# A gated recurrence's projections taken by head set, with three decay levels between them

## What was changed

Chunks now come in the order f of set 0 (two chunks), q of set 0, f of set 1, q of set 1. Set 1's raw gates and soft parts lie in `raw_gate[1]` and `soft[1]`, halves of `expo[0]` and buffer 5, so that the levels of set 0 can use `expo` and `zed` meanwhile. Levels 0, 1 and 2 of set 0 stand behind set 1's second f chunk, first q chunk and second q chunk; the rest of the table is spread anew. TensorE waits for all the Silu outputs ahead of the first v chunk; set 1's lie in banks 0 and 1.

```diff
-        column_chunks("hgrn_f", t["hgrn_w_in_2"][0], 1024, 4)
-        column_chunks("hgrn_q", t["hgrn_w_in_2"][0], 0, 4)
+        for w in range(2):
+            column_chunks(f"hgrn_f{w}", t["hgrn_w_in_2"][0], 1024 + 512 * w, 2)
+            column_chunks(f"hgrn_q{w}", t["hgrn_w_in_2"][0], 512 * w, 2)
...
+        raw_gate, soft = [expo[0], half(5, 0)], [zed[0], half(5, 1)]
...
@@ TensorE
+            half_columns("hgrn_f0", 0, 1)
+            for q in range(2):
+                half_columns("hgrn_q0", 4, q)
+            for q in range(2):
+                half_columns("hgrn_f1", 2, q)
+            decay_levels(1, HGRN_EARLY[0])
+            pe.wait_ge(s["f_out"], 2)
+            for q in range(2):
+                half_columns("hgrn_q1", 0, q)
+                decay_levels(1, HGRN_EARLY[1 + q])
             pe.wait_ge(s["f_out"], 4)
+            pe.wait_ge(s["qk_out"], 8)
...
@@ ScalarE
+            def forget(w, q):
+                n, cs = first[f"hgrn_f{w}"] + q, slice(512 * q, 512 * q + 512)
                 act.wait_ge(s["w_done"], n + 1)
+                a.activation(raw_gate[w][:, cs], bank(2 * w + q), ACT.Copy)
+                a.activation(k4[w][:, 2 * q : 2 * q + 2, :].rearrange("p h n -> p (h n)"), bank(2 * w + q), ACT.Sigmoid, scale=-1.0).then_inc(s["k_sig"], 1)
+                a.activation(soft[w][:, cs], bank(2 * w + q), ACT.Abs).then_inc(s["f_out"], 1)
+
+            def first_tail(w):
+                act.wait_ge(s["f_out"], 2 * w + 2)
+                a.activation(soft[w], soft[w], ACT.Exp, scale=-1.0).then_inc(s["tail_exp"], 1)
+                act.wait_ge(s["tail_exp"], 2 * w + 1)
+                a.activation(soft[w], soft[w], ACT.Ln, bias=1.0).then_inc(s["tail_done"], 1)
+
+            def second_tail(w):
+                act.wait_ge(s["gap_done"], w + 1)
+                a.activation(soft[w], g4[w].rearrange("p h n -> p (h n)"), ACT.Abs).then_inc(s["gap_abs"], 1)
+                act.wait_ge(s["gap_abs"], w + 1)
+                a.activation(soft[w], soft[w], ACT.Exp, scale=-1.0).then_inc(s["tail_exp"], 1)
+                act.wait_ge(s["tail_exp"], 2 * w + 2)
+                a.activation(soft[w], soft[w], ACT.Ln, bias=1.0).then_inc(s["tail_done"], 1)
+
+            def queries(w):
+                act.wait_ge(s["w_done"], first[f"hgrn_q{w}"] + 2)
+                for q in range(2):
+                    a.activation(q4[w][:, 2 * q : 2 * q + 2, :].rearrange("p h n -> p (h n)"), bank((4, 0)[w] + q), ACT.Silu).then_inc(s["qk_out"], 1)
+
+            for q in range(2):
+                ahead(first["hgrn_f0"] + q)
+                forget(0, q)
+            ahead(first["hgrn_q0"])
+            first_tail(0)
+            ahead(first["hgrn_q0"] + 1)
+            second_tail(0)
+            queries(0)
+            ahead(first["hgrn_f1"])
+            forget(1, 0)
+            ahead(first["hgrn_f1"] + 1)
+            decay_levels(1, HGRN_EARLY[0], 1.0)
+            forget(1, 1)
+            first_tail(1)
+            ahead(first["hgrn_q1"])
+            decay_levels(1, HGRN_EARLY[1], 1.0)
+            second_tail(1)
+            ahead(first["hgrn_q1"] + 1)
+            decay_levels(1, HGRN_EARLY[2], 1.0)
+            queries(1)
...
             act.wait_ge(s["w_done"], first["hgrn_v"] + 4)
+            act.wait_ge(s["summed"], 2)
...
@@ VectorE
+            ahead(first["hgrn_q0"])
+            gap(0)
+            ahead(first["hgrn_q0"] + 1)
             sum_gates(0)
             dve.wait_ge(s["att_zeroed"], 2)
+            dve.wait_ge(s["qk_out"], 6)
+            for q in range(2):
+                ahead(first["hgrn_f1"] + q)
+            decay_levels(1, HGRN_EARLY[0])
+            ahead(first["hgrn_q1"])
+            gap(1)
+            decay_levels(1, HGRN_EARLY[1])
+            ahead(first["hgrn_q1"] + 1)
+            sum_gates(1)
+            decay_levels(1, HGRN_EARLY[2])
             dve.wait_ge(s["qk_out"], 8)
...
-HGRN_LEVELS = [{1: [], 2: []},
-               {1: [0], 2: []},
-               {1: [1, 2], 2: []},
-               {1: [3, 4, 5], 2: []},
-               {1: [6, 7, 8], 2: [0]},
-               {1: [], 2: [1, 2]},
+HGRN_EARLY = [[0], [1], [2]]
+HGRN_LEVELS = [{1: [3, 4], 2: []},
+               {1: [5, 6], 2: []},
+               {1: [7, 8], 2: []},
+               {1: [], 2: [0, 1]},
+               {1: [], 2: [2]},
                {1: [], 2: [3, 4]},
-               {1: [], 2: [5, 6, 7, 8]}]
+               {1: [], 2: [5, 6]},
+               {1: [], 2: [7, 8]}]
```

More of the change, by code:

```diff
@@ L983, in _, with half_columns @@
             ple(0, T_X6)
-            turn_to_columns(T_X7, first["hgrn_f"], bank(0))
-            for q in range(1, 4):
-                n = first["hgrn_f"] + q
+            turn_to_columns(T_X7, first["hgrn_f0"], bank(0))
+            def half_columns(name, b, q):
+                n = first[name] + q
                 take(n)
[L990 to L994, removed]
+                columns(weights(n, KD, FG), bank(b + q)).then_inc(s["w_done"], 1)
+            half_columns("hgrn_f0", 0, 1)
[8 more added lines that the diff above has]
+                decay_levels(1, HGRN_EARLY[1 + q])
             pe.wait_ge(s["f_out"], 4)
+            pe.wait_ge(s["qk_out"], 8)
             for q in range(4):
@@ L1368, in _ @@
             turned(T_X7)
[L1369 to L1372, removed]
+            ahead(first["hgrn_f0"] - 1)
+            def forget(w, q):
+                n, cs = first[f"hgrn_f{w}"] + q, slice(512 * q, 512 * q + 512)
                 act.wait_ge(s["w_done"], n + 1)
[L1374 to L1399, removed]
@@ L1400, in _ @@
-            act.wait_ge(s["w_done"], first["hgrn_q"] + 4)
-            for q in range(4):
-                a.activation(q4[q // 2][:, 2 * (q % 2) : 2 * (q % 2) + 2, :].rearrange("p h n -> p (h n)"), bank(4 + q), ACT.Silu).then_inc(s["qk_out"], 1)
+                a.activation(raw_gate[w][:, cs], bank(2 * w + q), ACT.Copy)
+                a.activation(k4[w][:, 2 * q : 2 * q + 2, :].rearrange("p h n -> p (h n)"), bank(2 * w + q), ACT.Sigmoid, scale=-1.0).then_inc(s["k_sig"], 1)
+                a.activation(soft[w][:, cs], bank(2 * w + q), ACT.Abs).then_inc(s["f_out"], 1)
@@ L1968, in _ @@
             output_operand(T_X7)
-            ahead(first["hgrn_f"] - 1)
-            for q in range(4):
-                ahead(first["hgrn_f"] + q)
+            ahead(first["hgrn_f0"] - 1)
             def per_head(col, w):
@@ L1976, in _ @@
             heads4 = lambda ap: ap.rearrange("p (h n) -> p h n", h=4)
[L1977 to L1985, removed]
@@ L1986, in _, with gap @@
-            for w in range(2):
+            def gap(w):
+                dve.wait_ge(s["tail_done"], 2 + 2 * w)
+                step(v.scalar_tensor_tensor(soft[w], raw_gate[w], 0.0, soft[w], ALU.min, ALU.subtract))
+                v.tensor_tensor(g4[w], heads4(soft[w]), per_head(ga, w), ALU.add).then_inc(s["gap_done"], 1)
+                dve.wait_ge(s["k_sig"], 2 + 2 * w)
                 v.tensor_tensor(k4[w], k4[w], per_head(one, w), ALU.mult)
-            ahead(first["hgrn_q"] + 3)
-            step(v.memset(rot4[:, 0, :], 1.0))
@@ L1990, in sum_gates @@
             def sum_gates(w):
-                dve.wait_ge(s["tail_done"], 4 + w)
-                step(v.scalar_tensor_tensor(zed[w], g4[w].rearrange("p h n -> p (h n)"), 0.0, zed[w], ALU.max, ALU.add))
-                step(v.tensor_tensor(heads4(zed[w]), heads4(zed[w]), per_head(a1, w), ALU.add))
+                dve.wait_ge(s["tail_done"], 3 + 2 * w)
+                step(v.scalar_tensor_tensor(soft[w], g4[w].rearrange("p h n -> p (h n)"), 0.0, soft[w], ALU.max, ALU.add))
+                step(v.tensor_tensor(heads4(soft[w]), heads4(soft[w]), per_head(a1, w), ALU.add))
@@ L1994, in sum_gates @@
                 for h in range(4):
-                    last = v.tensor_tensor_scan(g4[w][:, h, :], rot4[:, 0, :], zed[w][:, 256 * h : 256 * h + 256], 0.0, ALU.mult, ALU.add)
+                    last = v.tensor_tensor_scan(g4[w][:, h, :], rot4[:, 0, :], soft[w][:, 256 * h : 256 * h + 256], 0.0, ALU.mult, ALU.add)
                 step(last)
                 v.tensor_scalar(negref[:, w, :, :], g4[w][:, :, 63:192:64], -1.0, None, ALU.mult).then_inc(s["summed"], 1)
+            for q in range(2):
+                ahead(first["hgrn_f0"] + q)
@@ L1999, in _ @@
+            step(v.memset(rot4[:, 0, :], 1.0))
+            ahead(first["hgrn_q0"])
+            gap(0)
+            ahead(first["hgrn_q0"] + 1)
             sum_gates(0)
             dve.wait_ge(s["att_zeroed"], 2)
+            dve.wait_ge(s["qk_out"], 6)
+            for q in range(2):
+                ahead(first["hgrn_f1"] + q)
[4 more added lines that the diff above has]
+            ahead(first["hgrn_q1"] + 1)
@@ L2005, in _ @@
                     decay_levels(c, HGRN_LEVELS[q][c])
-                if q == 1:
-                    sum_gates(1)
             for q in range(4):
```

## What the kernel has to compute

```python
proj = x @ w_in                       # 1024 -> q | f | v | gate, 1024 columns each
q = silu(proj[q]);  f = proj[f];  v = proj[v];  gate = proj[gate]
log_f = logaddexp(log(lb), log1p(-lb) + log_sigmoid(f))
k = (1 - lb) * sigmoid(-f)
# per chunk of 64 tokens, G = cumsum(log_f):
A[t, s] = sum_d q[t, d] * k[s, d] * exp(G[t, d] - G[s, d])      # s <= t
o = (q * exp(G)) @ state + A @ v
state = exp(G_last) * state + (k * exp(G_last - G)).T @ v
o = rms_norm(o, out_norm) * silu(gate)
return o @ w_o
```

## Where the time went without the edit

| | |
|---|---|
| median of 3 runs | 1478.94 us |
| profiled execution, its span | 1475.3 us |
| TensorE matmul busy | 91% of the span |
| VectorE, ScalarE busy | 60%, 42% |
| mean granted TensorE clock | 0.948 |
| HGRN2 layer's projections and levels | about 1056 to 1192 us |
| 1064 to 1105 us | TensorE busy 41.0, ScalarE 33.9, VectorE 25.7 us |
| 1105 to 1137 us | TensorE busy 26.8, ScalarE 19.0, VectorE 29.5 us; granted clock 0.79 |
| ScalarE's exponentials of set 0's level 0 | 1110.04 to 1112.39 |
| of level 1 | 1114.19 to 1118.01 |
| of level 2 | 1118.01, 1.04 us |
| table load ahead of the Sigmoid of the layer before, at 1040.71 | 1.28 us |

### Its profile

One profiled execution on the slowest core, in us unless ns is written; L12 is line 12 of the kernel. 1 busy time (PEld: TensorE's weight loads), 2 busy tenths in 40 slices (PEclk: granted clock), 3 DMA queues, 4 the chain that ended last, 5 costly groups with the idle time before them and its releaser, 6 DMA issues.

```text
span 1475.3 us, 20245 instructions
## 1 busy us (share of the span) xinstructions
PE 1338.9 (91%) x8207; PEld 1204.2 (82%) x8207; DVE 880.9 (60%) x1200; ACT 625.0 (42%) x740; POOL 79.3 (5%) x198
## 2 busy tenths in 40 slices
PE   6978899998998799998878999997998987999997
PEld 5867799997987699997766899996897877999975
DVE  5575755557476755556655645456568867544464
ACT  5354344442543344443342443433586442434342
POOL 2440000000000000000230000000000000000000
PEclk9989999997999899999899899998998998999998
DMA  7311466544441456553332556553653215555531
GB/s 257 123 58 40 161 188 193 189 151 126 168 171 57 146 187 192 189 178 107 136 115 93 171 172 198 185 186 114 214 172 115 88 37 171 189 184 195 173 139 57
DMA packets 128734, 220.69 MB, mean 150 GB/s; under 512 B 6905, under 2 KB 97041, under 8 KB 128673
## 3 DMA queue, kind: packets, MB, share of 16 engines
q1 hardware_dynamic: 125648, 209.83, 43.1%
q0 software_dynamic: 3024, 10.01, 2.3%
HBM read 218.77 MB, written 1.05 MB: 149 GB/s over the span
## 4 chain that ended last, share of the span: by engine, by line
PE 77%; DVE 14%; ACT 6%; issue 1%; DMA 1%; SPq 0%; DVEq 0%; ACTq 0%
PE ps L504 18%; PE ps L505 17%; PE ps L506 17%; PE ps L527 16%; DVE wlo L1444 2%; PE ps L779 2%; ACT whi L1033 1%; DVE y L1483 1%; DVE y L1515 1%; PE ps L595 1%; DVE stats L1486 1%; PE ps L610 1%; DVE x L1518 1%; ACT buf L1134 1%; PE ps L747 1%
## 5 line engine op out<-in xcount | busy, mean ns | idle before, releaser
L504 PE MATMUL ps<-xh,whi 128*128 128x256 f32 x1400 | 399.5, 285 | 6.1 <-ACT buf L1343 2.4
L505 PE MATMUL ps<-xh,wlo 128*128 128x256 f32 x1400 | 398.9, 285 | 0.0
L506 PE MATMUL ps<-xl,whi 128*128 128x256 f32 x1400 | 398.8, 285 | 0.0
L504 PEld LDWEIGHTS ps<-xh,whi 128*128 128x128 f32 x1400 | 271.4, 194 | 9.4 <-issue 5.0
L505 PEld LDWEIGHTS ps<-xh,wlo 128*128 128x128 f32 x1400 | 271.4, 194 | 1.8
L506 PEld LDWEIGHTS ps<-xl,whi 128*128 128x128 f32 x1400 | 271.4, 194 | 0.0
L1444 DVE TENSOR_TENSOR wlo<-raw,whi 128x2048 fp32r<-128x2048 f32 (+3 forms) x81 | 180.9, 2247 | 96.6 <-ACT whi L1033 96.5
L1638 DVE TENSOR_TENSOR wlo<-raw,whi 128x2048 fp32r<-128x2048 f32 x60 | 137.5, 2292 | 134.9 <-ACT whi L1113 134.9
L1033 ACT ACTIVATE whi<-raw 128x2048 fp32r<-128x2048 f32 (+3 forms) x81 | 151.3, 1872 | 113.6 <-PE ps L527 92.9
L1601 DVE TENSOR_TENSOR wlo<-raw,whi 128x2048 fp32r<-128x2048 f32 x60 | 137.5, 2292 | 88.0 <-ACT whi L1077 88.0
L504 PE MATMUL ps<-whi,hh 128*128 128x512 f32 x432 | 168.7, 391 | 0.0
(11 more groups left out here) (312 smaller groups left out, 1427.4 us busy)
## 6 DMA issues: line engine op xcount, KB each, us to landing
raw<-in_ffn_w_in SPq DMA_DIRECT2D x44, 1024.0 KB, 5.1
raw<-in_mlp_w_up SPq DMA_DIRECT2D x32, 1024.0 KB, 5.7
raw<-in_mlp_w_down SPq DMA_DIRECT2D x32, 1024.0 KB, 4.9
raw<-in_ffn_w_down SPq DMA_DIRECT2D x22, 1024.0 KB, 4.9
raw<-in_hgrn_w_in SPq DMA_DIRECT2D x16, 1024.0 KB, 5.3
raw<-in_b_w_in SPq DMA_DIRECT2D x12, 1024.0 KB, 5.2
raw<-in_a_w_in SPq DMA_DIRECT2D x8, 1024.0 KB, 5.6
raw<-in_ple_w_gate SPq DMA_DIRECT2D x8, 1024.0 KB, 5.0
```

The costliest lines, as they stand in the source:

```text
L504: mm(o, a[0], b[0], start=start, stop=False)
L505: mm(o, a[1], b[0], start=False, stop=False)
L506: return mm(o, a[0], b[1], start=False, stop=stop)
```

## On the chip

Slower: a run takes 0.63% more time than it did.

The changed kernel takes 1485.54 us (median of 6 runs, 1483.97 to 1492.01) against 1479.3 us of the kernel before, timed beside it. The ratio is 1.0063, 95% interval 1.0044 to 1.0082, so it is slower by 6.5 to 12 us; one of the six runs of the kernel before took 2220.03 us and is left out of the ratio. The medians by themselves are 6.2 us apart. The profiled execution took 1492.01 us, span 1490.2: 5.0 us of its 14.9 us over the span of before lie ahead of the HGRN2 stage, in code that is the same in both, so the stage is compared by its own length.

The account below looks back on a forecast made before the run. TensorE was taken to bound the stage, its gate preparation chained through ScalarE; nine more table loads and early levels put TensorE 12.5 us behind, steadier levels return about 4, so 1487 us, slower by 8, range 1480 to 1494.

Parts of the forecast that it names:

- nearly full: ScalarE in the gate preparation before the change: already almost without idle time from 1059.15 to 1105.13.
- Nine more loads, fourteen up to set 1's Silu: ScalarE's function order in the new kernel: fourteen table loads where there were five, nine more at 1.28 us, 11.5 us.
- done with set 1's Silu: End of ScalarE's work ahead of the v chunks: with added loads and levels, less vanished waits, about 1118.
- the some 6 us of waits that were to go: ScalarE's stretch ahead of the v chunks: some 6 us of its waits go, subtracted from added loads and levels.
- about 7, 6 and 3 us at levels 0, 1 and 2: TensorE's waits in the new order: about 7 us for level 0, 6 for level 1, 3 for level 2.
- VectorE's gate sums: TensorE's wait at level 2 in the new order: about 3 us, behind these sums.
- The eight chunks and three levels: TensorE's work ahead of the first v chunk: f and q chunks and levels 0 to 2 behind it at 1126.
- three v chunks: TensorE after the early levels: 5.5 us each, reaching 1143 where it was at 1130, 12.5 us behind.
- The steadier levels: Levels after the first three v chunks: steadier in the new order, giving back about 4 us.
- The strongest other way: Rival for the stage: waits overlap better, old losses vanish whole without price in front, about 1466 us; faster given 7%.
- the old losses: TensorE's waits and slow stretches behind the first v chunks and at set 1's level 0, some 14 us, the change's target.
- slow matmuls behind each wait: TensorE at levels 0, 1 and 2 in the new order: repeats slow matmuls after each wait; no separate size given.

## Looking back

### Why the prediction was right

The main cause of the loss is that the new order makes ScalarE change its function table nine times more, at 1.283 us each, in a stretch where TensorE waits for what ScalarE hands over, directly or through VectorE. TensorE's waits in the HGRN2 stage (from the layer's first transposes to the first product with v behind the levels) rose from 8.3 to 17.8 us, and the stage grew by 9.03 us (141.28 to 150.31). With Copy in place of Sigmoid, Ln and Silu, so that all loads but one are gone, both orders wait 7.7 us, and the new order's stage is 2.3 us longer than the old one's: 6.7 of the 9.03 us go with the loads. With nine more loads and nine activations of one column, which force them, the old order's stage grows to 152.07 us, with 18.0 us of waits.

Point by point:

- ScalarE was held to be nearly full before the change. In the 46.0 us from its first row on an f product to the end of the Silu rows it had been idle for 8.4, mostly in the first half. The runs agree on what that means: nine loads and nine tiny activations put into the old order, 13.3 us of ScalarE's time, made the stage 10.8 us longer.
- Nine more loads, fourteen up to set 1's Silu, were counted from the order of the functions. The trace has 15 with the Exp behind it, against six, and ScalarE's busy time in the stage grew by 12.1 us, from 88.1 to 100.2.
- ScalarE was to be done with set 1's Silu 67 us into the stage (1118 on the clock of before). It was done at 71.1 us. The term that missed is the some 6 us of waits that were to go: its idle time fell from 8.4 to 5.5 us, and 2.38 of these stand ahead of the Silu itself, for TensorE's last q chunk. The Silu itself held nothing up, as TensorE waited until 72.6 us for level 2's operand.
- TensorE was to wait about 7, 6 and 3 us at levels 0, 1 and 2 of the first head set. It waited 7.47, 6.60 and 2.64 us. The third was put down to VectorE's gate sums. That holds with the loads in: set 1's sums end at 1127.3 and level 2's operand follows at once, but the sums had themselves been waiting for ScalarE, and without the loads the wait at level 2 is gone.
- The eight chunks and three levels were to be done 75 us into the stage (1126 on the clock of before); it was 76.05. From there three v chunks were to take 5.5 us each. They took 6.86, 5.58 and 5.58 us, the first at a reduced clock, which puts the new kernel 14.7 us behind (76.05 + 18.02 - 79.33, where the old one has the same work done); forecast 12.5. The steadier levels gave back the other 5.7, forecast 4. That these two misses nearly cancel is luck.
- The strongest other way, overlap good enough that the old losses vanish at no price, did not come about. From the first v chunk on 14.3 us of the old losses did vanish, but 23.3 us were paid ahead of it. (Its time was given as 1466 us; 1478.94 less some 14 is 1465.)
- The predicted time was 1487 us. The median was 1485.54 us; over the kernel before that is 6.2 us by the medians and 9.3 by the ratio of 1.0063, where 8 were forecast. The forecast had slow matmuls behind each wait, but no term for how much they differ from one kernel or execution to the next: stage less waits lies between 130.1 and 134.9 us in eight kernels with the same matmuls. So a hit within 2 us owes something to chance.

The Trainium skill, page "ScalarE: Activation LUTs", section "What ACT_TABLE_LOAD costs", gives about 1283 ns for the load and 1380 ns more for a drain, 2.66 us for a switch. The trace agrees on the load (1283 ns mean) and shows no such drain in this stretch: one activation ends at 1081.67, the load starts at 1081.69, the next activation at 1082.98. By that figure nine switches would cost ScalarE 24 us, an estimate from the page; it was 12.1 us busier. The same page of the Trainium skill, section "Table sets: the hidden batching unit", advises to batch calls by set, which is what the old order did and the new one undid. That section also tells of a set that holds both Exp and Ln, so that one load serves both; in this stretch of the trace a load stands between every Exp and Ln, in either direction.

Two things remain open. Whether a better order of ScalarE's functions would make the early levels pay was only touched: with set 1's second Sigmoid ahead of level 0's exponentials, which saves two loads, the first v chunk came 2.84 us sooner, but the rest of the stage took 2.69 us longer, at a mean granted clock of 0.94 against 0.98. And the 2.3 us by which the new order without loads is longer than the old one without loads (4.1 us by the ratios of all runs) are not waits. TensorE was busy for 129.95 and 127.52 us with the same matmuls, so they go with the granted clock, but which of its drops belongs to the order and which to chance, single profiles don't tell.

### What to carry to other kernels

Before interleaving two halves of a computation, write down the functions of ScalarE in the new order and count the changes of table: here the split by halves alone took the loads from 6 to 12, and the levels between made them 15. What a load costs is read from the engine that waits: taking out 14 loads, 18.0 us of ScalarE's time, gave 10.2 us of stage back in the new order, and taking out 5, 6.4 us, gave 3.5 in the old. Levels of work put into an in-order queue early help only if what they need is ready early; here TensorE waited 16.7 us for the three of them. Look at the cause of a wait in the trace two engines back: here the rows said VectorE, and VectorE was waiting for ScalarE.

### What the runs showed of the hardware

The granted clock does not follow from the length of a wait alone. In the changed kernel, behind a wait of 1.09 us and the 16 small matmuls that followed, eight matmuls took 2.09 us, at a granted clock of 1.00:

```profile
1168.13 2.00 PE L781 MATMUL ps<-buf 128*128 128x64 f32 x16 [1.09 <-DVE buf L1750]
1169.94 2.09 PE L529 MATMUL ps<-whi,xh 128*128 128x512 f32 x8
```

In the kernel with set 1's second Sigmoid ahead of level 0's exponentials, at the same place of the program, behind a wait of 1.10 us and the same 16, they took 3.58 us, at a granted clock of 0.53:

```profile
1158.97 1.22 PE L781 MATMUL ps<-buf 128*128 128x64 f32 x9 [1.10 <-DVE buf L1750]
...
1160.78 3.58 PE L529 MATMUL ps<-whi,xh 128*128 128x512 f32 x8
```

The first is the rate of 2.4 GHz, the second near that of 1.2 GHz. Whole executions differ too, in equal code: the one profiled after the change ran its first 50 us at a mean granted clock of 0.86, the one before at 0.94, and still stood 0.85 us ahead at 82 us. From 100 to 150 us the clocks were 0.86 and 0.97, and at 150 us it was 5.9 us behind; 5.0 of them were left where the HGRN2 stage begins. A stage's own length, and within it the waits by themselves, tell more of a change of some microseconds than one execution's whole time.
